# Convolution chunks divided five and three between VectorE and the pair ScalarE with GpSimd

### What is the reference?

```python
D_MODEL, SEQ, CONV_W = 1024, 256, 31

def conv_mixer(h, w_in, b_in, dw, dw_b, ln_g, ln_b, w_out, b_out):
    z = h @ w_in + b_in
    a, g = jnp.split(z, 2, axis=-1)
    z = a * jax.nn.sigmoid(g)
    z = lax.conv_general_dilated(z, dw[:, None, :].astype(z.dtype), window_strides=(1,),
                                 padding=[(CONV_W - 1, 0)],
                                 dimension_numbers=('NWC', 'WIO', 'NWC'),
                                 feature_group_count=D_MODEL) + dw_b
    z = jax.nn.silu(layernorm(z, ln_g, ln_b))
    return z @ w_out + b_out
```

### What does the change do?

Chunk 6 moves from the list of ScalarE and GpSimd to that of VectorE, as its fourth of five; chunk 7 becomes the fifth. Nothing else changes; the number of steps taken beside each weight tile stays 5 on VectorE and 4 on ScalarE.

```diff
-CONV_VECTOR, CONV_GPSIMD = (1, 3, 5, 7), (0, 2, 4, 6)
+CONV_VECTOR, CONV_GPSIMD = (1, 3, 5, 6, 7), (0, 2, 4)
 CONV_TAPS_A_TILE, CONV_PRODUCTS_A_TILE = 5, 4
```

### What did one profiled run look like?

The page is one execution under the profiler, slowest core; times in us unless marked ns, Lnnn a source line. Parts: engine busy times, 40 slices in busy tenths (PEclk is TensorE's granted clock), DMA queues, the critical chain, the costliest instruction groups (busy, mean ns, idle before and its releaser), DMA issues. The chain is left out here.

```text
span 3603.1 us, 64851 instructions
## 1 busy us (share of the span) xinstructions
PE 3286.4 (91%) x20874; PEld 2927.9 (81%) x20874; DVE 2279.8 (63%) x4522; ACT 1791.0 (50%) x3631; POOL 1141.9 (32%) x1207
## 2 busy tenths in 40 slices
PE   7997999997599986998999999996899989999997
PEld 7987898985499864897789999986579868899996
DVE  7965687878477454688645555554467784455555
ACT  6547545457544442456544444453355574444443
POOL 2233021217222000186643333300004786333333
PEclk9998999999799998999999999997599999999999
DMA  5541687872287542451355555643034405555554
GB/s 181 181 129 39 207 322 256 321 268 88 86 300 262 164 140 88 143 179 41 127 176 184 185 186 185 202 144 109 1 103 161 140 23 186 168 184 185 186 186 146
DMA packets 163125, 590.86 MB, mean 164 GB/s; under 512 B 18596, under 2 KB 19236, under 8 KB 162728
## 3 DMA queue, kind: packets, MB, share of 16 engines
q1 hardware_dynamic: 143824, 521.95, 43.8%
q10 hardware_dynamic: 19160, 67.18, 4.9%
HBM read 588.00 MB, written 1.06 MB: 163 GB/s over the span
## 5 line engine op out<-in xcount | busy, mean ns | idle before, releaser
L319 PEld LDWEIGHTS ps<-hT,parts 128*128 128x128 f32 x12864 | 1595.5, 193 | 84.4 <-DVE parts L143 38.1
L319 PE MATMUL ps<-hT,parts 128*128 128x256 f32 x12864 | 1612.8, 285 | 51.6 <-DVE parts L143 29.3
L143 DVE TENSOR_TENSOR parts<-ring,parts 128x512 fp32r<-128x512 f32 x1786 | 1188.1, 700 | 598.4 <-ACT parts L138 589.2
L138 ACT ACTIVATE parts<-ring 128x512 fp32r<-128x512 f32 x1930 | 1156.4, 628 | 585.0 <-PE ps L319 553.9
L319 PE MATMUL ps<-parts,gatedT 128*128 128x512 f32 x4128 | 1010.1, 397 | 7.6 <-DVE parts L143 7.6
L319 PEld LDWEIGHTS ps<-parts,gatedT 128*128 128x128 f32 x4128 | 764.2, 190 | 174.8 <-POOL gatedT L1052 7.9
L1188 POOL TENSOR_TENSOR gatedT<-acted,iota 128x256 fp32r<-128x256 f32 x264 | 166.7, 631 | 1423.2 <-PE ps L319 1195.3
L1159 ACT ACTIVATE acted<-ps 128x256 f32<-128x256 f32 x264 | 101.9, 386 | 586.7 <-PE ps L319 586.6
L143 POOL TENSOR_TENSOR parts<-ring,parts 128x512 fp32r<-128x512 f32 x144 | 185.2, 1306 | 587.6 <-ACT parts L138 586.4
L1191 POOL TENSOR_TENSOR gatedT<-acted,gatedT 128x256 fp32r<-128x256 f32 x264 | 313.6, 1188 | 20.7
L1172 DVE TENSOR_TENSOR acted<-acted,big 128x256 f32<-128x256 f32 x176 | 74.9, 425 | 359.5 <-ACT acted L1159 359.5
(11 more groups left out here) (345 smaller groups left out, 2142.9 us busy)
## 6 DMA issues: line engine op xcount, KB each, us to landing
ring<-wts SPq DMA_DIRECT2D x965, 512.0 KB, 3.5
big<-mod_wts ACTq DMA_DIRECT2D x112, 512.0 KB, 4.9
big<-rows SPq DMA_DIRECT2D x15, 512.0 KB, 5.2
big<-mod_bias ACTq DMA_DIRECT2D x14, 512.0 KB, 4.3
big<-mod_rows SPq DMA_DIRECT2D x4, 512.0 KB, 4.8
big<-peer_keys SPq DMA_DIRECT2D x2, 1024.0 KB, 5.4
x<-x_in SPq DMA_DIRECT2D x1, 1024.0 KB, 5.1
big<-s_bc ACTq DMA_DIRECT2D x4, 256.0 KB, 3.3
```

What stands on the lines that cost most here:

```text
L138: act.activation(self.part(n, half, 0), self.raw(n, half), ACT.Copy).then_inc(self.hi_done, 1)
L143: v.tensor_tensor(self.part(n, half, 1), self.raw(n, half), self.part(n, half, 0).bitcast(F32), ALU.subtract).then_inc(self.lo_done, 1)
L319: last = pe.matmul(out, a(x), b(y), start=start and x + y == 0, stop=stop and x == 1)
```

### How fast was the old version?

| what | value |
|---|---|
| time, median of 3 | 3607.91 us (3604.35 to 3609.57) |
| profiled execution, own time | 3605.99 us |
| its span | 3603.1 us |
| busy, TensorE matmul / VectorE / ScalarE / GpSimd | 91% / 63% / 50% / 32% |
| granted TensorE clock, mean | 0.953 |
| granted TensorE clock, 880 to 900 / 900 to 926 / 926 to 945 us | 0.66 / 0.50 / 0.77 |
| DMA share, 880 to 945 us | 0.00 |

### What was predicted before the run?

ScalarE and GpSimd were taken to bound the convolution's tail: 14.2 us from the last chunk's end plus 4.4 us from the mean made 18.6, net 16.5 after give-back. 3607.9 - 16.5 = 3591.4; forecast 3591.5 us, between 3586 and 3598.

### What happened to the run time?

The edit hardly moved the run time (-0.18%).

In the comparison the changed kernel took 3599.57 us (median of 13 executions, 3594.5 to 3605.72) against 3604.41 us for the kernel before (13 executions, 3602.91 to 3610.49). The ratio is 0.9982, 95% interval 0.9974 to 0.9991: about 6.5 us faster, with 3.2 to 9.4 us inside the interval; the two medians themselves lie 4.8 us apart. The profiled execution of the changed kernel took 3596.42 us, span 3594.6 us; before it was 3605.99 us, span 3603.1 us.

The account below looks back on a forecast made before the run.

Parts of the forecast that it names:

- The main cause of the gain: Convolution tail: ScalarE and GpSimd are the limit; with one chunk less the pair ends at 902.95 us instead of 925.74.
- VectorE gets a chunk more, which cost 13.57 us: Convolution tail: VectorE's added chunk costs 13.57 us, so it ends last, at about 911.5 us, 14.2 us before 925.74.
- The mean is mostly done early, which takes off 4.4 us more: Mean behind the convolution: six chunks done early, 4 of 16 matmuls left, about 1.5 of 5.86 us; 4.4 us saved.
- forecast 18.6: Start of the subtraction of the mean: 18.6 us earlier, from 14.2 us at the last chunk's end and 4.4 us.
- The variance may meet the slow clock, +2 us: Variance behind the mean: with the mean's work split and mostly early, it may run at the slow clock, giving back 2 us.
- Net 16.5 us: Whole kernel: 18.6 us gained in the tail less what is given back, 16.5 us off 3607.9 us, making 3591.4 us.
- The strongest way to a loss: Row product: TensorE stays at the lower clock, 27.18 us becomes about 49, 22 more, total about 3613 us; slower: chance 0.02.

### Why the direction was right and the size too large

The forecast was 3591.5 us (3586 to 3598), a gain of 16.5 us. The measured gain is 6.5 us by the ratio (0.9982, interval 0.9974 to 0.9991), 4.8 us by the medians and 4 us by the ratio of a second set of executions (0.9989, 0.9979 to 0.9999); the measured median of 3599.57 us lies above the range. Two amounts make up most of the miss: the chunk that VectorE took over cost 3.7 us more than its forecast price, and 3.9 us were lost behind the stage, which the forecast had put at nothing.

**The main cause of the gain was foreseen.** The kernel is faster because the pair of ScalarE and GpSimd, which was the last to end its share of the convolution, has a chunk less. GpSimd's last chunk ended at 925.74 us before and at 901.99 in the changed kernel; VectorE, which had sat idle 34.18 us, took the chunk and ended at 914.17. The part of the kernel from the sums beside the convolution to the end of its output projection fell from 105.63 to 94.36 us, 11.3 us. Two traces of each kernel agree within 0.2 us, and with the end of the stage pushed back again, by seven computations on VectorE (12.5 us) whose results are not used, the kernel took 1.0000 times the time of before (0.9990 to 1.0009).

**"VectorE gets a chunk more, which cost 13.57 us" was the first term too small.** The chunk cost 17.26 us (896.91 to 914.17), 3.7 more. Its price was read from a chunk whose gating product, the one instruction ahead of the chunk's taps, had taken 0.80 us. The product of the fifth chunk, which reads two tiles in SBUF, took 4.57 us, until 0.2 us after GpSimd began its last addition. With GpSimd's last chunk cut short, so that it was done at 892.80, the same product took 0.42 us and the subtraction of the mean started at 912.65 us instead of 916.34. So the new division had a coupling that the sum left out: VectorE's last chunk could not get going until GpSimd had come to its last addition, and moving another gating product from VectorE to GpSimd only made this one longer (5.91 us, until 0.2 us after the new start of that addition).

The Trainium skill, page "SBUF — State Buffer", section "Who interferes with whom", states that a VectorE instruction with two SBUF inputs contends with a GpSimd instruction that reads SBUF. The trace agrees: 4.57 us against 0.42, while the taps, whose accumulators are in PSUM, kept their pace beside GpSimd (28 of them in 11.05 us with its additions and without). The same page of the Trainium skill states in its section "Summary: rules for kernel authors" that of two such instructions the second one to issue is fully blocked until the first finishes. This held for the product at 883.32 us, which took 0.82 us, but not for the fifth chunk's: VectorE was held through some six additions of 0.7 us each, not one.

**"The mean is mostly done early, which takes off 4.4 us more" held.** Twelve of the 16 matmuls ran at 902.42, beside VectorE's work. From the end of the last chunk to the subtraction it took 6.40 us before and 2.17 in the changed kernel, 4.2 us less. The four matmuls left took 2.07 us instead of the 1.5 forecast, and most of that was made up by the mean starting 0.06 us behind the last chunk instead of 0.50. The chunk's end and this together gave 14.75 us (15.80 less 1.05 that the trace was ahead already) instead of the forecast 18.6.

**"The variance may meet the slow clock, +2 us" came true, at 2.5 us.** It took 6.22 us instead of 3.72, after TensorE had been idle for 7.54 us ahead of the last four matmuls of the mean; the clock in its windows was 0.50 to 0.61. With 14 matmuls whose result is not used put into that gap it took 3.72 us again at clock 1.00, and the reciprocal behind it started 3.5 us earlier. Before, the mean ran in one burst, at 0.50 from 926 to 930 us, the clock was at 0.90 from 930 to 933 us, and the variance had the benefit; with the burst split in two this was lost. The row product behind lost 0.7 us more (21.94 to 22.60 us from its first matmul to ScalarE's table activation), and 0.3 us went between stages. So 18.6 - 3.85 - 2.5 - 0.7 - 0.3 = 11.3 us.

**"Net 16.5 us" left out everything behind the stage.** From the output projection to the end the instructions are the same, but two traces of the changed kernel need 2621.8 us there and two of the kernel before 2617.8, 4.0 us less. One share of it was found: 48 and 24 matmuls behind idle stretches of 2.28 and 2.17 us took 7.37 and 4.63 us in the changed kernel and 6.01 and 3.14 in the first trace before. The clock was 0.58 over the first 3.7 us of the 48 in the changed kernel and 0.59 over the first 2.2 us of the 24; before it was 1.00 over both. For the 24 that is a matter of the execution at least in part: the second trace of the kernel before has 6.01 and 4.27. The changed kernel delayed to within 0.13 us of the old position has 7.37 and 4.64, so the position in time alone doesn't decide it. The 48 took 6.01 us in both traces of the kernel before and 7.33 to 7.51 in all six with the chunks at five and three. What in the kernel makes the rest longer was not settled. With this loss, 11.3 - 3.9 = 7.4 us are left in the traces, inside the interval of the medians.

The Trainium skill, page "TensorE: Matmul & The Clock Gate", part 1, states that the matmul array runs at half rate or at full rate by how busy it has been, and that the number of slow matmuls varies from run to run of one kernel. The traces agree with both: 3.72 us with TensorE kept busy against 6.22, and 3.14 against 4.27 us for the same 24 matmuls in two traces of one kernel.

**The strongest way to a loss did not come.** TensorE did not stay at the lower level through the row product: from its first matmul to ScalarE's table activation it took 22.60 us against 21.94 before, 0.7 us more where this case had 22.

### What carries over to other kernels?

When work moves from one engine to its neighbour, price it in the company it will have: the same product cost 0.80 us in one place and 4.57 us where GpSimd's additions ran without a gap, so the receiving engine's end hung on the giving engine's end. If a move also breaks a burst of matmuls in two, count the part behind the gap at the lower clock. And compare the whole kernel behind the change as well as the stage: here 4 us of the 11.3 gained were lost again, in the traces, in stages that had not been touched.

### What did the runs show of the hardware that had not been expected?

- VectorE's product of two SBUF tiles stood for 4.57 us beside an unbroken row of GpSimd additions, and ended 0.2 us after the start of the last one, ahead of which GpSimd waits for its own semaphore (a pause of 0.08 us). This was the same in two kernels with different ends (901.40 and 901.20; 902.10 and 901.89).
- What told these products from others shows in the moment of their start, in the eight traces of all kernels. A gating product that VectorE started 0.40 to 0.64 us ahead of GpSimd's next addition got in before it: the product took 0.73 to 0.96 us and that addition 0.90 to 0.93 instead of 0.73 (so the one at 883.32 us, 0.82 us). One product in each trace started 0.14 us before GpSimd paused for 0.08 us, ahead of the last addition of a chunk (at 850.12 us in the changed kernel); it took 0.42 us. The five that started 0.14 to 0.16 us ahead of an addition with no such pause stood for 4.55 to 5.91 us, until the next pause. No run moved the start alone, so it is not shown that this moment decides.
- Behind an idle stretch of TensorE of 2.17 us, the same 24 matmuls of the same kernel took 3.14 us in one execution and 4.27 us in another, which had in part run at the lower clock level.
